# Eight adaLN weight pieces move from the loops and the attention to five stage boundaries

## The chip, the cores and the metric

The kernel runs on one core of one Trainium2 chip. The metric is the device time of one execution in microseconds (us). Five engines work on their own queues and wait for each other through semaphores: TensorE (PE) multiplies matrices into the banks of PSUM, VectorE (DVE) and ScalarE (ACT) do elementwise work, GpSimd (POOL) here only takes roots, and SyncE (SP) issues most transfers. ACT issues transfers as well.

## What is computed

Two networks run one after the other on 256 tokens of width 1024. The first has two layers; each is an FFN, a mixer (differential attention in layer 0, neighbourhood attention in layer 1) and a second FFN, on the tokens and, up to layer 1's mixer, on 256 context tokens as well. Each of the three parts is modulated by nine vectors per layer (adaLN), which come from the condition `c` by one product with a weight of 1024 x 9216:

```
for i in range(DEPTH):
    mx = (silu_c @ ada_w[i] + ada_b[i]).reshape(B, N_MOD, 1, D)
    mc = (silu_cc @ ada_w[i] + ada_b[i]).reshape(N_MOD, D)
    hx = _ffn_sublayer(hx, (mx[:, 0], mx[:, 1], mx[:, 2]), g[0], g[1], ffn_w_in[i, 0], ffn_w_out[i, 0])
    ...
    hx = hx + mx[:, 5] * _rmsnorm(yx, g[3])
    hx = _ffn_sublayer(hx, (mx[:, 6], mx[:, 7], mx[:, 8]), g[4], g[5], ffn_w_in[i, 1], ffn_w_out[i, 1])
```

`_ffn_sublayer` is `h + 0.5 * gate * rmsnorm((silu(a) * b) @ w_out)` of the modulated, normed `h`. The second network (two hybrid layers, hy0 and hy1) isn't touched by the change. All inputs are float32.

## The kernel before

The stages run in the order ffn00, da, ffn01, ffn10, na, ffn11, hy0, hy1 (`STAGES`). Activations lie transposed, as 8 chunks of 128 features by 512 columns (256 context, 256 tokens).

*Products.* Every large product is made of three matmuls per chunk (lines 915 to 917): both operands are split into a rounded high part and the rest. Weights come in blocks through two raw buffers (`wraw`, SP's queue); ACT makes the high part (`wh`, line 1602, `lead`) once PE has let go of that buffer, DVE the rest (`wl`, line 2096, `rest`), and SP loads the next block over the raw one after that. An FFN goes in two parts of 12 and 10 chunks of its inner width. Each part has a loop over the gate products (`gates`, two weight blocks in each turn, 48 matmuls of 512 columns each) and then the output product (`out_proj`, eight blocks of 36 or 30 matmuls).

*adaLN pieces.* The 2 x 9216 columns of `ada_w` are cut into 36 pieces of 512 columns, 2 MB each. For a piece ACT issues its load; PE multiplies it in 64 matmuls of 128 columns (`ada_mul`, line 820); ACT copies the result out as a row (`ada_out`, line 1564); PE transposes the row (`ada_turn`, line 830: "the turn"); DVE adds it to `mod` (`ada_add`, line 2015). There is one row, so a piece's product waits for the copy of the one before, a copy waits for the turn of the one before, and a turn for DVE's add of the one before. Before the change five pieces run ahead of ffn00; ffn00 and ffn01 carry eleven each, one in every turn of their loops; da carries four, in its steps 4, 12, 20 and 28 (`ADA_TAIL`, landing in `yT`); ffn10 carries five, in the loop of its second part (`ada_parts`). In a loop the turn of a piece stands ahead of the second block of the next turn, so the last turn of ffn00 and of ffn01 is made in the stage that carries the next piece. The loop of ffn10 has none behind it, and the turn follows at once.

*Attention.* da_heads and na_heads run in steps written out by hand: each step of PE holds one product of the projection, the scores of a later item, and the transposes and value product of earlier ones. Results go to the banks 0 and 1 in turn (`da_products`, `na_products`); a bank is used again once the engine that reads it has freed it.

*A stage boundary.* After the output product PE sums squares (line 856), spreads the root of the norm after the stage over all partitions (first spread, line 866), and then that of the norm before the next stage (second spread, line 866 again). Between the two DVE computes six small steps and GpSimd a root. After the second, DVE (`residual`) makes the next stage's input chunk by chunk: scale, add, norm, then ACT's `shift` (lines 1593 and 1594) and DVE's rest (`low`, line 2081). The first products of the next stage (`together`) take three banks at once and wait for each of the eight chunks in turn. Behind the last chunk DVE makes the rest of the second half of the next weight block (`rest_part`, line 2114).

The plan of pieces before the change:

```
        ADA_STAGES = ("ffn00", "ffn01", "ffn10")
        ADA_TAIL = [4, 12, 20, 28]
        ADA_TAIL_FIRST = 16
```

Of the kernel before, what the change touches and what calls it, by code (L numbers as in the profile page):

```python
# [14 lines left out]
P = 128  # L15
# [156 lines left out]
def build(nc, A, out, const, tab_dram, rows_dram):  # L172
    with ExitStack() as ctx:
# [51 lines left out]
        sc = ada_buf[:, 0:DC * 32].rearrange("p (k n) -> p k n", n=32)  # L225
# [25 lines left out]
        adaw = [w.rearrange("p (k n) -> p k n", k=DC) for w in adaw]  # L251
        ada_cols = [A["ada_w"][l].rearrange("(k p) n -> p k n", p=P) for l in range(LAYERS)]
# [69 lines left out]
        ada_full = sem("ada_full")  # L322
        ada_rows = sem("ada_rows")
# [256 lines left out]
        def da_products():  # L580
# [17 lines left out]
            for n in DA_STEPS:  # L598
# [9 lines left out]
                if n in ADA_TAIL:  # L608
                    take(("turn", n), None, 0)
                    take(("ada", n), None, 0)  # L610
# [8 lines left out]
        def na_products():  # L619

            plan, uses, full, turn = {}, list(GA_USES), GA["spread", 7][2], 0
            for m in range(-8, 24):
# [4 lines left out]
                uses[bank] += 1  # L627
            return plan, uses
# [4 lines left out]
        def ada_parts(st):  # L633

            return (False, True) if st == "ffn10" else (st in ADA_STAGES,) * 2
# [169 lines left out]
        def _(pe):  # L805
# [5 lines left out]
            def ada_mul(w, landed, value, o=psum[6]):  # L811
# [6 lines left out]
                for k in range(DC):  # L818
                    for j in range(4):
                        ins = mm(o[32 * j:32 * j + 32, 0:P], sc[:, k, :], w[:, k, j * P:j * P + P],  # L820
                                 start=(k == 0), stop=(k == DC - 1))
# [10 lines left out]
            def ada_next(carries):  # L832
                if carries:
                    n = tl["ada"].now()
                    before = ADA_HEAD + (len(ADA_TAIL) if tl["ada"].n > ADA_TAIL_FIRST else 0)
                    ada_mul(adaw[ADA_HEAD - 1], ada_in[ADA_HEAD - 1], n * 16 + 16 * (2 - before))
# [54 lines left out]
            def postnorm(st, c0):  # L891
# [10 lines left out]
                spread(T - c0)  # L902
                spread(T - c0)

# [60 lines left out]
            def da_heads():  # L965
# [16 lines left out]
                w = weights(1, DC, 256)  # L982

                for n in DA_STEPS:
# [75 lines left out]
                    if n in ADA_TAIL:  # L1060
                        ada_turn(ga("turn", n))
                        ada_mul(adaw[-1], ada_in[-1], 16 * (ADA_TAIL.index(n) + 1), ga("ada", n))
# [5 lines left out]
            def na_heads():  # L1068
# [17 lines left out]
                w = weights(1, DC, 256)  # L1086

                for m in NA_STEPS:
                    g, i = da_unit(m)
                    n, j = divmod(m, 2)  # L1090
                    if i is not None and m >= -5:
# [351 lines left out]
            for n in range(ADA_HEAD):  # L1443
                ada_mul(adaw[n], ada_in[n], 16)
# [7 lines left out]
            for st in run:  # L1452
                c0, streams = shape_of(st)
                if st.startswith("ffn"):
# [21 lines left out]
                    for part, kc in enumerate((F0, FC - F0)):  # L1476
                        carries = ada_parts(st)[part]
# [5 lines left out]
                        if st == "ffn10" and part == 1:  # L1483
# [73 lines left out]

# [1163 lines left out]
```

## Time and profile before

| | us |
|---|---|
| median of three runs | 2489.59 |
| lowest, highest | 2488.76, 2499.67 |
| the profiled execution: its time | 2494.8 |
| the profiled execution: its span, first to last instruction | 2492.9 |
| PE busy in it | 2341.6 (94%) |
| DVE busy | 1239.6 (50%) |
| ACT busy | 1022.9 (41%) |
| mean granted clock of PE, as a share of 2.4 GHz | 0.968 |

The profile has one row for each instruction or run of equal ones: when it starts, how long it takes, on which engine, from which line, and in brackets the idle time of the engine ahead of it and what ended that. The matmuls' ends are modelled, and rows overlap; the distance between two starts is the better measure of a step. "DVEq" and "ACTq" are the queues of DVE and ACT: the engine waited for a semaphore that the queue raised.

### The profile page before, as it was taken

The page shows a single profiled execution, that of the slowest core. Times are in us where ns is not written, and L with a number is a line of the kernel's source. Part 1 is how long each engine was busy: PE and PEld are TensorE (multiplying, and loading weights), DVE is VectorE, ACT ScalarE, POOL GpSimd, SP SyncE. Part 2 cuts the span into 40 slices and gives each one's busy share as a digit, 9 for nine tenths or more (in the row PEclk, how much of TensorE's full clock was granted, in tenths as well). Part 3 has the DMA queues.
Part 4 walks back from the last instruction along what each step waited for, and adds up shares of the span by engine and source line. Part 5 has one row for each costly group of instructions (what it writes and reads, how often), then busy time and mean ns, then how long its engine had stood idle before and what let it go on. Part 6 is the DMA issues. An engine that isn't in the chain of part 4 may idle for free.

```text
span 2492.9 us, 41414 instructions
## 1 busy us (share of the span) xinstructions
PE 2341.6 (94%) x15342; PEld 2007.9 (81%) x15342; DVE 1239.6 (50%) x1709; ACT 1022.9 (41%) x1459; POOL 33.5 (1%) x35
## 2 busy tenths in 40 slices
PE   6999999899898999998999999899789979998998
PEld 5888888777677888887888877777689979988997
DVE  4332335755656322337432336655564576856765
ACT  4332224543455332235322224543554455344543
POOL 0000000000000000000000000000000000000000
PEclk8999999999999999999999999999999999999999
DMA  9553553322214544542333643422245543214221
GB/s 305 186 177 93 170 175 94 114 90 85 85 35 135 157 142 139 168 131 72 103 87 106 193 138 95 113 79 69 68 135 169 160 139 112 69 54 138 85 69 52
DMA packets 396899, 298.16 MB, mean 120 GB/s; under 512 B 10846, under 2 KB 358756, under 8 KB 396644
## 3 DMA queue, kind: packets, MB, share of 16 engines
q1 hardware_dynamic: 363274, 231.12, 31.2%
q10 hardware_dynamic: 33498, 65.35, 7.3%
q8 instruction: 80, 1.31, 0.2%
q14 instruction: 47, 0.39, 0.1%
HBM read 295.38 MB, written 1.06 MB: 119 GB/s over the span
## 4 chain that ended last, share of the span: by engine, by line
PE 80%; DVE 10%; ACT 4%; issue 3%; DMA 1%; SPq 1%; DVEq 0%; POOL 0%; ACTq 0%; POOLq 0%
PE banks L915 23%; PE banks L916 22%; PE banks L917 22%; DVE wl L2096 3%; PE banks L1173 3%; PE banks L820 2%; ACT wh L1602 2%; DVE wl L2114 1%; PE banks L1024 1%; SPq L671 1%; PE banks L1045 1%; DMA scratch<-in_ada_w 1%; PE banks L1131 1%; PE banks L1031 0%; PE banks L1221 0%
## 5 line engine op out<-in xcount | busy, mean ns | idle before, releaser
L915 PE MATMUL banks<-uR,wh 128*128 128x512 f32 (+2 forms) x2368 | 835.7, 353 | 41.7 <-DVE uR L2081 25.7
L916 PE MATMUL banks<-uR,wh 128*128 128x512 f32 (+2 forms) x2368 | 821.2, 347 | 0.0
L917 PE MATMUL banks<-uR,wl 128*128 128x512 f32 (+2 forms) x2368 | 819.7, 346 | 0.0
L2096 DVE TENSOR_TENSOR wl<-wraw,wh 128x2048 fp32r<-128x2048 f32 (+2 forms) x214 | 453.1, 2117 | 428.0 <-ACTq L1542 423.2
L1602 ACT ACTIVATE wh<-wraw 128x2048 fp32r<-128x2048 f32 (+2 forms) x224 | 398.7, 1780 | 482.6 <-PE banks L917 450.7
L915 PEld LDWEIGHTS banks<-uR,wh 128*128 128x128 f32 (+1 forms) x2368 | 458.8, 194 | 105.0 <-issue 41.3
L917 PEld LDWEIGHTS banks<-uR,wl 128*128 128x128 f32 (+1 forms) x2368 | 458.1, 193 | 52.9
L916 PEld LDWEIGHTS banks<-uR,wh 128*128 128x128 f32 (+1 forms) x2368 | 458.8, 194 | 49.7 <-issue 0.5
L915 PE MATMUL banks<-gR,wh 128*128 128x512 f32 (+1 forms) x704 | 256.5, 364 | 4.6 <-DVEq L2002 4.5
L916 PE MATMUL banks<-gR,wh 128*128 128x512 f32 (+1 forms) x704 | 255.4, 363 | 0.0
L917 PE MATMUL banks<-gR,wl 128*128 128x512 f32 (+1 forms) x704 | 255.3, 363 | 0.0
L2639 DVE TENSOR_TENSOR half<-half,banks 128x512 f32<-128x512 f32 (+1 forms) x88 | 54.7, 622 | 400.7 <-PE banks L917 390.2
L915 PEld LDWEIGHTS banks<-gR,wh 128*128 128x128 f32 x704 | 132.9, 189 | 27.4 <-DVEq L2002 3.7
L917 PEld LDWEIGHTS banks<-gR,wl 128*128 128x128 f32 x704 | 132.9, 189 | 20.6
L916 PEld LDWEIGHTS banks<-gR,wh 128*128 128x128 f32 x704 | 132.9, 189 | 20.2
L1912 ACT ACTIVATE half<-banks 128x512 f32<-128x512 f32 (+1 forms) x88 | 47.9, 545 | 169.0 <-PE banks L917 140.6
L915 PE MATMUL banks<-wh,uR 128*128 128x256 f32 (+1 forms) x320 | 93.2, 291 | 2.2 <-DVEq L2002 2.2
L917 PE MATMUL banks<-wh,uR 128*128 128x256 f32 (+1 forms) x320 | 90.5, 283 | 0.0
L916 PE MATMUL banks<-wl,uR 128*128 128x256 f32 (+1 forms) x320 | 90.5, 283 | 0.0
L1922 ACT ACTIVATE yT<-banks 128x512 f32<-128x512 f32 (+1 forms) x32 | 17.4, 545 | 159.6 <-PE banks L917 159.6
L1593 ACT ACTIVATE uR<-yT,mod,coefA 128x256 fp32r<-128x256 f32 x88 | 52.2, 594 | 56.4 <-DVE yT L2072 56.3
L2644 DVE TENSOR_TENSOR gR<-half,gR 128x512 f32 (+1 forms) x88 | 55.1, 626 | 30.5 <-DVE wl L2096 30.5
(305 smaller groups left out, 2398.0 us busy)
## 6 DMA issues: line engine op xcount, KB each, us to landing
wraw<-in_ffn_w_in SPq DMA_DIRECT2D x176, 512.0 KB, 5.0
ada_buf<-in_ada_w ACTq DMA_DIRECT2D x27, 2048.0 KB, 8.3
wraw<-in_w_in SPq DMA_DIRECT2D x56, 512.0 KB, 4.5
wraw<-in_ffn_w_out SPq DMA_DIRECT2D x64, 384.0 KB, 4.1
wraw<-in_ffn_w_out SPq DMA_DIRECT2D x64, 320.0 KB, 3.7
wraw<-in_da_w_in SPq DMA_DIRECT2D x24, 512.0 KB, 4.5
wraw<-in_na_w_in SPq DMA_DIRECT2D x24, 512.0 KB, 4.4
yT<-in_ada_w ACTq DMA_DIRECT2D x4, 2048.0 KB, 8.4
```

Of the source, the lines that this page charges most:

```text
L671: sp.dma_start(dst, src).then_inc(w_in[s], 16)
L820: ins = mm(o[32 * j:32 * j + 32, 0:P], sc[:, k, :], w[:, k, j * P:j * P + P], start=(k == 0), stop=(k == DC - 1))
L915: mm(o, a[0], b[0], start=first, stop=False)
L916: mm(o, a[0], b[1], start=False, stop=False)
L917: return mm(o, a[1], b[0], start=False, stop=last)
L1173: ins = mm(o[:, h * P:h * P + P], a, b, start=(k == 0), stop=(k == len(parts) - 1))
L1593: A_(uR[:, 0, k, a], yT[:, k, a], ACT.Identity, **at_)
L1602: do(A_(wh[:, s, 0:n], wraw[:, s, 0:n], ACT.Copy), w_hi)
L1912: do(A_(half[:, s, 0:w], o[:, 0:w], ACT.Silu), silu_ready)
L2096: do(V.tensor_tensor(wl[:, s, 0:n], wraw[:, s, 0:n], wh[:, s, 0:n].bitcast(F32), ALU.subtract), w_lo)
L2639: do(V.tensor_tensor(half[:, s, 0:w], half[:, s, 0:w], o[:, 0:w], ALU.mult), free_a, free_b, gm_ready)
L2644: do(V.tensor_tensor(gR[:, 1, k, c0:T], half[:, s:s + 1, 0:w], gR[:, 0, k, c0:T].bitcast(F32), ALU.subtract), g_ready)
```

## The change

Eight of the 36 pieces get a new place; the others stay where they were.

- Loops: ffn10's loop carries no piece any more (`ADA_STAGES`), da carries one in place of four (`DA_PIECE = 4`), and turns stand in its steps 4 and 12 (`DA_TURNS`).
- Boundaries: `FILLS` puts two pieces at ffn00 to da, one at da to ffn01, two at ffn01 to ffn10, two at ffn10 to na and one at na to ffn11. Of two, the first stands between the spreads and the second behind the second spread; a single one stands behind the second spread.
- Loads: ACT issues them (`fill_load`) behind the loop of an FFN's second part, ahead of its output product, and behind the attention's steps in da and na. Two pieces, so two buffers: the old one in `ada_buf`, and a new one in the part of `scratch` that is the rest of the next input (chunks 1 to 7) and a chunk of `big`. Therefore DVE's `low` of chunk 1 now waits for the second piece's product. In na the buffers are parts of `ada_buf` and `probn`.
- Turns: the last piece of the loops of ffn00 and ffn01 is turned right behind the loop; that of a boundary in the first block of ffn10 and ffn11, in step 4 of da and in the new step 4 of na (`NA_TURN`), where it takes a bank in turn with the products.
- The condition vector `sc` gets a buffer of its own (`silu_c`); two coefficients of layer 1 are computed later (`coef_in(1, 2)` behind na, `coef_out(1, 2)` in ffn11).

```diff
-        ADA_STAGES = ("ffn00", "ffn01", "ffn10")
-        ADA_TAIL = [4, 12, 20, 28]
-        ADA_TAIL_FIRST = 16
+        ADA_STAGES = ("ffn00", "ffn01")
+        FILLS = {"ffn00": 2, "da": 1, "ffn01": 2, "ffn10": 2, "na": 1}
+        ADA_MID_FIRST, ADA_MID = 16, 4
+        DA_PIECE, DA_TURNS, NA_TURN = 4, (4, 12), 4
...
+        def fill_parts(st, j):
+
+            if st == "na":
+                return [(ada_buf[:, 1280:4864].rearrange("p (k n) -> p k n", k=7), 0, 7),
+                        (probn[:, 0:1, 0:ADA_N], 7, 8)]
+            if j == 0:
+                return [(adaw[ADA_HEAD - 1], 0, DC)]
+            return [(scratch[:, 9 * T:16 * T].rearrange("p (k n) -> p k n", k=7), 0, 7),
+                    (bigc[:, 10:11, 0:ADA_N], 7, 8)]
...
                 spread(T - c0)
+                to, n = run[run.index(st) + 1], FILLS.get(st, 0)
+                o, turned = (psum[0], psum[1]) if to in ("da", "na") else (psum[6], psum[7])
+                if n == 2:
+                    fill_mul(st, 0, o)
                 spread(T - c0)
+                if n == 2:
+                    ada_turn(turned)
+                if n:
+                    fill_mul(st, n - 1, o)
...
+                    if m == NA_TURN:
+                        slot, before, _ = NG["turn", m]
+                        pe.wait_ge(ga_free[slot], before)
+                        ada_turn(psum[slot])
...
-                            if s and carries:
+                            if s and (carries or first and st != run[0]):
                                 ada_turn()
...
-                        if st == "ffn10" and part == 1:
+                        if carries and part == 1:
                             ada_turn()
...
+            def fill_load(st):
+
+                for j in range(FILLS.get(st, 0)):
+                    l, c = divmod(tl["ada"].n + j, N_MOD * D // ADA_N)
+                    for dst, k0, k1 in fill_parts(st, j):
+                        act.dma_start(dst, ada_cols[l][:, k0:k1, c * ADA_N:(c + 1) * ADA_N]).then_inc(fill_in[j], 16)
...
                     last_scaled(l, sub, streams)
+                    if FILLS.get(st) == 2:
+                        ada_out(fill_bank(run[run.index(st) + 1]))
...
+                if k == 1 and FILLS.get(run[run.index(to) - 1]) == 2:
+                    dve.wait_ge(ada_full, tl["ada"].n + 2)
                 dve.wait_ge(uh_ready, tl["uh"].up())
...
                 low(to, streams, DC - 1)
                 dve.sem_inc(free, 1)
                 dve.sem_inc(free2, 1)
+                if FILLS.get(st) == 2:
+                    ada_add(psum[1] if to in ("da", "na") else psum[7])
```

PE's queue at the boundary from ffn00 to da, before: the two spreads (`identR,rootR`) and the first product of da (`uR,wh`).

```order
L866 MATMUL banks<-identR,rootR 128x128 [waits small_free1,diag_ready]
L866 MATMUL banks<-identR,rootR 128x128 x7
L866 MATMUL banks<-identR,rootR 128x128 [waits small_free0,diag_ready]
L866 MATMUL banks<-identR,rootR 128x128 x7
L915 MATMUL banks<-uR,wh 128x512 [waits u_ready,w_half,w_lo]
```

The same place now (`silu_c` is the condition, `gs` the row that is turned; a matmul of the program is two in the profile):

```order
L890 MATMUL banks<-identR,rootR 128x128 [waits small_free1,diag_ready]
L890 MATMUL banks<-identR,rootR 128x128 x7
L838 MATMUL banks<-ada_buf,silu_c 32x128 [waits ada_rows,fill_in0]
L838 MATMUL banks<-ada_buf,silu_c 32x128 x31
L890 MATMUL banks<-identR,rootR 128x128 [waits small_free0,diag_ready]
L890 MATMUL banks<-identR,rootR 128x128 x7
L848 MATMUL banks<-cst,gs 128x128 [waits ada_added,ada_rows]
L838 MATMUL banks<-scratch,silu_c 32x128 [waits ada_rows,fill_in1]
L838 MATMUL banks<-scratch,silu_c 32x128 x27
L838 MATMUL banks<-big,silu_c 32x128 x4
L947 MATMUL banks<-uR,wh 128x512 [waits u_ready,w_half,w_lo]
```

One piece has come between the spreads, and a turn and a second piece behind them.

PE's queue at the end of the loop of ffn00's second part, before: the loop's last piece, its branch, and the output product (`gR,wh`).

```order
L820 MATMUL banks<-ada_buf 32x128 [waits ada_rows,ada_in4]
L820 MATMUL banks<-ada_buf 32x128 x31
L156 REGISTER_ALU
L156 COMPARE_AND_BRANCH
L1490 MATMUL banks<-cst,t5w 5x384 [waits t5_set,small_free1,tables_in,misc_in]
L156 UNCONDITIONAL_BRANCH
L156 ISA
L841 REGISTER_ALU [waits w_lo]
L915 MATMUL banks<-gR,wh 128x512 [waits g_ready,gemm_free0]
```

And now:

```order
L838 MATMUL banks<-ada_buf,silu_c 32x128 [waits ada_rows,ada_in4]
L838 MATMUL banks<-ada_buf,silu_c 32x128 x31
L156 REGISTER_ALU
L156 COMPARE_AND_BRANCH
L848 MATMUL banks<-cst,gs 128x128 [waits ada_added,ada_rows]
L1531 MATMUL banks<-cst,t5w 5x384 [waits t5_set,small_free1,tables_in,misc_in]
L156 UNCONDITIONAL_BRANCH
L156 ISA
L865 REGISTER_ALU [waits w_lo]
L947 MATMUL banks<-gR,wh 128x512 [waits g_ready,gemm_free0]
```

The turn of the loop's last piece (L848) has come between the loop and the output product; it waits for ACT's copy of the row (`ada_rows`).

ACT's queue at the same place now, from the copy of the loop's last row to the first split of the output product's weights:

```order
L1615 ACTIVATE gs<-banks 128x128 [waits ada_turned]
L1581 REGISTER_ALU
L156 REGISTER_ALU [waits act_step]
L156 COMPARE_AND_BRANCH
L1604 DMA ada_buf<-in_ada_w 128x8x512
L1604 DMA scratch<-in_ada_w 128x7x512
L1604 DMA big<-in_ada_w 128x512
L1653 ACTIVATE wh<-wraw 128x1280 [waits w_in0,gemm_full]
```

The three transfers of two pieces are new there; before, the split followed the branch.

## Rows read from the trace of the kernel before

**Rows 1.** The page's first part: busy time of each engine, share, instructions.

```profile
PE 2341.6 (94%) x15342; PEld 2007.9 (81%) x15342; DVE 1239.6 (50%) x1709; ACT 1022.9 (41%) x1459; POOL 33.5 (1%) x35
```

**Rows 2.** ACT timeline (start, length, what): Silu every second block, ffn10, first part, then second.

```profile
1245.75 0.60 ACT L1912 ACTIVATE half<-banks 128x512 f32<-128x512 f32 x1 [2.76 <-DVEq L2002]
...
1267.51 0.60 ACT L1912 ACTIVATE half<-banks 128x512 f32<-128x512 f32 x1 [2.76 <-DVEq L2002]
...
1424.32 0.60 ACT L1912 ACTIVATE half<-banks 128x512 f32<-128x512 f32 x1 [4.33 <-PE banks L917]
...
1448.33 0.60 ACT L1912 ACTIVATE half<-banks 128x512 f32<-128x512 f32 x1 [4.33 <-PE banks L917]
```

**Rows 3.** PE timeline at the end of the loop of ffn10's second part.

```profile
1488.60 1.95 PE L820 MATMUL banks<-ada_buf 128*32 128x128 f32 x64
1492.10 0.33 PE L830 MATMUL banks<-cst,gs 128*128 128x128 f32 x1 [1.54 <-ACTq L1542]
1492.49 0.47 PE L915 MATMUL banks<-gR,wh 128*128 128x512 f32 x1
```

**Rows 4.** PE timeline, da, step 20: turn, then the product behind the piece.

```profile
651.12 0.27 PE L830 MATMUL banks<-cst,gs 128*128 128x128 f32 x1
...
653.21 0.39 PE L915 MATMUL banks<-wh,uR 128*128 128x256 f32 x1
```

**Rows 5.** DVE timeline, da, step 28 and the next.

```profile
694.15 0.16 DVE L2015 TENSOR_TENSOR mod<-mod,banks 128x8 f32<-128x8 f32 x1 [2.46 <-PE banks L830]
694.56 1.23 DVE L2238 TENSOR_REDUCE negm<-banks 128x2 f32<-128x1024 f32 x1 [0.24 <-DVE mod L2015]
```

**Rows 6.** PE timeline, ffn00 to da: second spread, first product, first product of the last chunk.

```profile
446.20 1.46 PE L866 MATMUL banks<-identR,rootR 128*128 128x128 f32 x8 [3.67 <-DVEq L2002]
451.99 0.77 PE L915 MATMUL banks<-uR,wh 128*128 128x512 f32 x1 [4.33 <-DVE uR L2081]
...
468.73 0.39 PE L915 MATMUL banks<-uR,wh 128*128 128x512 f32 x1
```

**Rows 7.** DVE timeline at the same boundary: `low` of chunks 1 and 7.

```profile
453.55 0.69 DVE L2081 TENSOR_TENSOR uR<-yT,uR 128x512 fp32r<-128x512 f32 x1
...
467.43 0.69 DVE L2081 TENSOR_TENSOR uR<-yT,uR 128x512 fp32r<-128x512 f32 x1 [1.28 <-ACT yT L1594]
```

**Rows 8.** PE timeline: first products of ffn01, na and ffn11, and ffn11's next weights.

```profile
769.66 0.76 PE L915 MATMUL banks<-uR,wh 128*128 128x512 f32 x1 [4.10 <-DVE uR L2081]
...
1564.91 0.76 PE L915 MATMUL banks<-uR,wh 128*128 128x512 f32 x1 [3.80 <-DVE uR L2081]
...
1813.95 0.55 PE L915 MATMUL banks<-uR,wh 128*128 128x256 f32 x1 [2.27 <-DVE uR L2081]
...
1830.82 0.38 PE L915 MATMUL banks<-uR,wh 128*128 128x256 f32 x1 [2.93 <-DVEq L2002]
```

**Rows 9.** Windows (us, each engine's busy time, PE's clock, DMA share, GB/s): ffn00 to da.

```profile
442.60:446.10 3.50, 0.00 (x0) 0.00 (x0) 2.66 (x10) 0.00 (x0) 1.01 (x1) 1.00 0.59 196
...
452.00:456.80 4.80, 4.80 (x11) 3.77 (x12) 4.80 (x9) 3.81 (x9) 0.00 (x0) 0.50 0.01 3
```

**Rows 10.** PE timeline ahead of ffn00: a piece at the half clock.

```profile
46.77 3.64 PE L820 MATMUL banks<-ada_buf 128*32 128x128 f32 x64 [0.41 <-DMA ada_buf<-in_ada_w]
```

**Rows 11.** DMA issues (size, median us to landing): 1444 to 1448, then 1493 to 1496.

```profile
ada_buf<-in_ada_w ACTq DMA_DIRECT2D x1, 2048.0 KB, 8.2
wraw<-in_ffn_w_in SPq DMA_DIRECT2D x2, 512.0 KB, 9.0
...
wraw<-in_ffn_w_out SPq DMA_DIRECT2D x2, 320.0 KB, 3.5
```

**Rows 12.** ACT timeline, ffn10's last output product: split of its fourth block.

```profile
1506.37 1.28 ACT L1602 ACTIVATE wh<-wraw 128x1280 fp32r<-128x1280 f32 x1 [2.85 <-PE banks L917]
```

**Rows 13.** DVE timeline at the same place: rest of that block.

```profile
1507.81 1.49 DVE L2096 TENSOR_TENSOR wl<-wraw,wh 128x1280 fp32r<-128x1280 f32 x1 [0.67 <-ACTq L1542]
```

**Rows 14.** DVE timeline, na, step 4: copy that empties the step's bank.

```profile
1637.63 0.42 DVE L2341 COPY big<-banks 128x256 f32<-128x256 f32 x1
```

More of the change, by code:

```diff
@@ L251, in build @@
         adaw = [w.rearrange("p (k n) -> p k n", k=DC) for w in adaw]
+        adak = [[w[:, k, :] for k in range(DC)] for w in adaw]
         ada_cols = [A["ada_w"][l].rearrange("(k p) n -> p k n", p=P) for l in range(LAYERS)]
@@ L322, in build @@
         ada_full = sem("ada_full")
+        fill_in = [sem(f"fill_in{j}") for j in range(2)]
         ada_rows = sem("ada_rows")
@@ L627, in na_products @@
                 uses[bank] += 1
+                if m == NA_TURN:
+                    bank = turn % 2
+                    turn += 1
+                    plan["turn", m] = (bank, uses[bank], full)
+                    uses[bank] += 1
             return plan, uses
@@ L631, in build, with chunks_of @@
         SC0, TR0 = 32, 32
-        def ada_parts(st):
-            return (False, True) if st == "ffn10" else (st in ADA_STAGES,) * 2
+        def fill_parts(st, j):
[6 more added lines that the diff above has]
+                    (bigc[:, 10:11, 0:ADA_N], 7, 8)]
+        def chunks_of(parts):
+            return [dst[:, k - k0, :] for dst, k0, k1 in parts for k in range(k0, k1)]
         SIZES = []
@@ L834, in ada_next, with fill_mul @@
                     n = tl["ada"].now()
-                    before = ADA_HEAD + (len(ADA_TAIL) if tl["ada"].n > ADA_TAIL_FIRST else 0)
-                    ada_mul(adaw[ADA_HEAD - 1], ada_in[ADA_HEAD - 1], n * 16 + 16 * (2 - before))
+                    before = ADA_HEAD + (ADA_MID if tl["ada"].n > ADA_MID_FIRST else 0)
+                    ada_mul(adak[ADA_HEAD - 1], ada_in[ADA_HEAD - 1], n * 16 + 16 * (2 - before))
+            fills = [Tally() for j in range(2)]
+            def fill_mul(st, j, o):
+                parts = fill_parts(st, j)
+                ada_mul(chunks_of(parts), fill_in[j], fills[j].up(16 * len(parts)), o)
             def bank(pool, frees):
@@ L1476, in _ @@
                     for part, kc in enumerate((F0, FC - F0)):
-                        carries = ada_parts(st)[part]
+                        carries = st in ADA_STAGES
                         ada = [(tl["ada"], 1), (tl["adat"], 1)] if carries else []
@@ L1556, in ada_load, with fill_bank @@
                     act.dma_start(adaw[ADA_HEAD - 1], ada_cols[l][:, :, bass.ds(i * ADA_N + c * ADA_N, ADA_N)]).then_inc(ada_in[ADA_HEAD - 1], 16)
+            def fill_load(st):
[3 more added lines that the diff above has]
+                        act.dma_start(dst, ada_cols[l][:, k0:k1, c * ADA_N:(c + 1) * ADA_N]).then_inc(fill_in[j], 16)
+            def fill_bank(to):
+                return psum[0] if to in ("da", "na") else psum[6]
             def ada_out(o=psum[6], *free):
@@ L1898, in _ @@
                         ada_out()
+                    elif FILLS.get(run[run.index(st) - 1]):
+                        ada_out(fill_bank(st))
                 if st.startswith("ffn"):
@@ L1902, in _ @@
                     for part, kc in enumerate((F0, FC - F0)):
-                        carries = ada_parts(st)[part]
+                        carries = st in ADA_STAGES
                         ada, n0 = [(tl["ada"], 1)] if carries else [], tl["ada"].n
@@ L1918, in _ @@
                                 ada_out()
+                        if part == 1:
+                            fill_load(st)
                         if part == 0:
@@ L2336, in na_heads @@
                         tables(n + 3)
+                    if m == NA_TURN:
+                        slot = NG["turn", m][0]
+                        ada_add(psum[slot], ga_free[slot])
                     if i is not None:
@@ L2628, in _ @@
                     w = T - c0
+                    if st != run[0] and st not in ADA_STAGES:
+                        ada_add()
                     for part, kc in enumerate((F0, FC - F0)):
-                        ada = [(tl["ada"], 1)] if ada_parts(st)[part] else []
+                        ada = [(tl["ada"], 1)] if st in ADA_STAGES else []
                         with repeat(dve, kc // 2, (gemm, 4), (own, 6 + len(ada)), (tl["silu"], 2), (tl["gh"], 2),
@@ L2649, in _ @@
                                 rest_next()
+                    if st in ADA_STAGES:
+                        ada_add()
                     if st == "ffn00":
@@ L2660, in _ @@
                     elif st == "ffn10":
-                        ada_add()
                         coef_out(1, 1)
-                        coef_in(1, 2)
+                    elif st == "ffn11":
                         coef_out(1, 2)
@@ L2678, in _ @@
                         na_heads()
+                        coef_in(1, 2)
                     def copied(k):
```

36 lines of the change are left out of this document (19 added, 17 removed).

## Prediction

> **What bounds the kernel now.** The page's first part is read first: TensorE (PE) is busy for 94% of the span, VectorE (DVE) for 50%, ScalarE (ACT) for 41% [rows 1]. So an edit is worth what it takes out of PE's queue, plus or minus what it does to PE's few waits. Next come the ACT and PE timelines of the stretches that the change touches. In the FFN loops PE never waits: the loop's period is its matmuls and nothing else [rows 2]. PE waits at the stage boundaries, for a chain of small DVE, GpSimd and ACT steps: at the first boundary 3.67 us before the second spread (L866) and 4.33 us before the next stage's first product (L915) [rows 6]; at three of the others it waits 2.27 to 4.10 us ahead of that product [rows 8], and ffn01 to ffn10 repeats the first to within 0.2 us. So the same 64 matmuls cost their full length in a loop and perhaps nothing in a wait.
>
> **The change part by part.** The sum is made against the profiled execution (2494.8 us, span 2492.9); the median of the three runs is 2489.6, which is 5.2 lower, and the difference that I find is taken off both.
>
> *The loop of ffn10, second part.* Two weight blocks take 1267.51 - 1245.75 = 21.76 us in the first part, which carries no piece, and 1448.33 - 1424.32 = 24.01 in the second, which does [rows 2]. A piece with its turn thus costs 2.25 us. Five turns of the loop lose it: **-11.2**. Nothing else is late there: the first part shows the bare loop at 21.76.
>
> *The end of that loop.* PE ran the last piece from 1488.60, waited 1.54 us for ACT to copy the row out, turned it, and went on at 1492.49 [rows 3]. Of these 3.89 us the piece is 1.95, which is counted above; the turn with its wait is 1.94: **-1.9**.
>
> *The attention da.* Steps 12, 20 and 28 lose their piece, 20 and 28 their turn. At step 20 PE went from the turn (651.12) straight through the piece to the next product (653.21): 2.09 us without a gap [rows 4]. Step 12 keeps its turn and loses the piece, 1.95. In step 28 PE is not the bound: DVE stood idle for 2.46 us until that step's turn, added it at 694.15, and only then took the next maximum (L2238, 694.56), on which ACT and PE wait [rows 5]. The maximum can move up by these 2.46 + 0.41 at most, and needs PE's scores, so I take 1.9, about the piece itself. Bounds: step 28 may give nothing, or piece and turn whole. **-5.95**, between -4.0 and -6.2.
>
> *New turns behind the loops of ffn00 and ffn01.* Both now end as the loop of ffn10 did, with a turn for which PE must wait until ACT has copied the row. The price is that of [rows 3], 1.94 each, and the output product behind it is bound by PE: **+3.9**.
>
> *Single turns elsewhere.* One stands in the first block of ffn10: at most 2.25 - 1.95 = **+0.3**. The one in ffn11 comes ahead of a wait of 2.93 us for the next weights [rows 8] and costs nothing. The one in na's step 4 takes up a bank, so that step 5's product must take the bank that step 4 has just filled: DVE empties it at 1637.63 [rows 14], about when that product began (1638.0), and DVE's add now comes ahead of that copy. **+0.5**, from 0.3 to 1.0.
>
> *The pieces in the waits.* A piece takes 1.95 us at the full clock [rows 3] and 3.64 at the half [rows 10]. At ffn00 to da the first goes into the 3.67 us ahead of the second spread: it fits at either. The second follows that spread (end 447.66), behind a turn of some 0.4: done at 450.0, or 451.8 at the half clock, just ahead of the first product at 451.99 [rows 6]. The DVE step that now waits for this piece (low, chunk 1, which overwrites its landing buffer) starts at 453.55 [rows 7], so it is still covered by 1.7. Queued behind it on DVE are the other chunks, which PE needs one by one. At da to ffn01 and na to ffn11 the only piece follows the second spread, into 4.10 and 2.27 us [rows 8]. ACT copies the first piece's row in a stretch in which it has no other work [rows 9]. I cost the eight at **0**; at the half clock the one at na to ffn11 would run 1.4 over.
>
> *The clock.* After these waits the granted clock is 0.50, the 1.2 GHz level, for the next 4.8 us [rows 9]. That loses little: chunks come from DVE every 2.3 us ((467.43 - 453.55) / 6), PE needs 2.0 for one (nine matmuls of 21.76 / 96 us), and it has nearly caught up by the last, which it starts at 468.73 where DVE ended it at 468.12 [rows 6, 7]. So a PE that stayed at 2.4 GHz could gain some 0.5 here, and by the same reading 0.4 at each of the two boundaries like it and 0.8 at na to ffn11; ffn10 to na is already at DVE's pace. About 2.0 at most, nothing at least. The pieces fill half of the two waits (4.3 of 8.0 us), so I take a third: **-0.7**.
>
> *The transfers.* ACT now issues two pieces (4 MB) at once behind the loops of ffn00, ffn01 and ffn10. SP's load of the output product's fourth block is issued just after and meets them. In a loop a piece lands 8.2 us after its issue, and the 512 KB loads issued 0.8 us after it land 9.0 us after theirs, where the 320 KB ones alone take 3.5 [rows 11]: the later loads come in behind the piece, at about 2.5 us for each further MB. So 8.2 + 2.1 x 2.5 + 0.6 x 2.5 = about 15 us from ACT's issue, which follows the last gate product by about 3 (a split and a copy on ACT): landed at +18.1. In ffn10 PE is through three blocks of 6.8 us (30 matmuls) at +20.5, and ACT's split (1.28) and DVE's rest (1.49) need 2.9 ahead of that [rows 12, 13]: due at +17.6. Late by **+0.5**, 0 to 3. In ffn00 and ffn01 the new turn has PE 3.8 later, and the load has 3 us to spare. da and na load one piece each, with no such load near.
>
> The Trainium skill has a rule on this (DMA: Bandwidth & Descriptors, "Queues, rings and completion order"): each DMA engine goes round the queues that have work, a packet from each. By that rule the block's load would not wait for the 4 MB, and the 0.5 would fall away; the landing of 9.0 us behind a piece [rows 11] speaks for a wait, so I keep it.
>
> *Sum:* -11.2 - 1.9 - 5.95 + 3.9 + 0.3 + 0.5 + 0 - 0.7 + 0.5 = **-14.6**: 2480.2 for a profiled execution, **2475.0** for the median.
>
> **The rivals.** *A: the pieces also keep the clock.* PE stays at 2.4 GHz through the boundaries, all 2.0 are got, and the load is not late: 1.3 + 0.5 more, 2473.2. For it speaks that the clock is still 1.00 during the first wait [rows 9], so that it fell only after that; against it that some 2 us of idle time remain right ahead of the products.
> The Trainium skill puts it so (TensorE: Matmul & The Clock Gate, "What's actually happening"): "the default state is throttled, and activity releases the throttle". By that rule A holds if the pieces count as activity; the clock of 1.00 in the first wait and 0.50 after both agrees with that, and what the pieces do is not shown.
>
> *B: the waits give part of it back.* If the clock is at the half level in the second wait, a turn and a piece take 4.1 us; with ACT's copy or DVE's add a little later than I read, each of the three double boundaries loses 1.5 in the DVE chain (and the 0.7 is gone), and na to ffn11 its 1.4: +6.6, 2481.6. For it: the half clock is granted exactly there. Against it: the 1.7 us of cover.
>
> *C: slower.* The load behind the 4 MB comes much later. If two pieces and the block move at half the rate read above, they take 30 us, so that the block lands 15 late in ffn10 and 12 late in ffn00 and ffn01: +39, 2514. It turns the result into a loss once the three stalls add up to 15, that is at some 21 us in place of 15. Against it: no row shows that rate.
>
> *D: it does not do what it says.* The order of PE's queue shows every piece at its new place, and the loop of ffn10 without one; what is left is that the attention gives nothing back, as its chain of ACT and DVE would take the bound: 5 less gained, 2480.
>
> **How the numbers follow.** Forecast 0.54, A 0.17, B 0.17, C 0.06, D 0.06. A measurement of this kernel can tell about 0.5% from no change, which is 12.4 us: 2477.1. The forecast lies 2.1 inside it, and given its open terms (attention, clock, transfers, each about 1) I give 0.85 of it to "faster", the rest to "within"; A is faster, B and D are within, C is slower but for 0.01: faster 0.63, within 0.32, slower 0.05. The range leaves out C and the far ends of A and B: 2470.5 to 2483.
>
> **What would show it.** In the profile after, ffn10's second part should run at 21.76 us for two blocks; PE should wait about 1.5 us ahead of a turn at the ends of ffn00 and ffn01; the pieces at the boundaries should last 1.95 us, with the second ended some 2 us ahead of the first product, and the chunks of DVE still 2.3 us apart. B shows as DVE idle ahead of its second low step, C as PE waiting in the fourth block of an output product, A as a granted clock of 1.00 through the boundary. I am wrong if the boundary grew from the first spread to the last chunk, or if step 28 of the attention gave back nothing.

## The result and the profile after

The changed kernel took 2482.39 us (median of eight runs, 2480.53 to 2487.12), the kernel before 2495.43 beside it (2488.76 to 2499.67): ratio 0.9952 with a 95% interval of 0.9939 to 0.9965, so 12.0 us less, between 8.7 and 15.2. That is 0.48% faster, just inside the 0.5% named with the prediction; two later comparisons on the same kernel gave 0.9938 [0.9921, 0.9955] and 0.9941 [0.9927, 0.9955]. One execution of the first of these took 4612 us, at the full granted clock and for a reason that no record shows; it is left out of that ratio, and the others lie between 2475 and 2487 us. The profiled execution took 2487.12 us, its span is 2485.3, against 2492.9 before.

Part 1 of the page after, to be held against [rows 1]: TensorE's share went from 94 to 95%, on the same number of matmuls. Part 5 shows where its waits went: ahead of the first matmul of the products (L947 now, L915 before) PE stands idle for 26.7 us, where the page before has 41.7.

```profile
PE 2353.5 (95%) x15342; PEld 2014.2 (81%) x15342; DVE 1238.6 (50%) x1709; ACT 1022.2 (41%) x1459; POOL 33.6 (1%) x35
...
L947 PE MATMUL banks<-uR,wh 128*128 128x512 f32 (+2 forms) x2368 | 836.3, 353 | 26.7 <-DVE uR L2134 10.1
```

The loop of ffn10, ACT timeline as in [rows 2]; the first two rows lie in the first part, the last two in the second:

```profile
1239.79 0.60 ACT L1958 ACTIVATE half<-banks 128x512 f32<-128x512 f32 x1 [2.76 <-DVEq L2053]
...
1261.55 0.60 ACT L1958 ACTIVATE half<-banks 128x512 f32<-128x512 f32 x1 [2.76 <-DVEq L2053]
...
1413.87 0.60 ACT L1958 ACTIVATE half<-banks 128x512 f32<-128x512 f32 x1 [2.76 <-DVEq L2053]
...
1435.63 0.60 ACT L1958 ACTIVATE half<-banks 128x512 f32<-128x512 f32 x1 [2.76 <-DVEq L2053]
```

Both parts now take 21.76 us for two blocks: the second part's 24.01 is gone.

PE timeline at the end of ffn00's loop, as in [rows 3], and then at the boundary ffn00 to da, as in [rows 6]:

```profile
377.39 1.95 PE L838 MATMUL banks<-ada_buf,silu_c 128*32 128x128 f32 x64
380.89 0.33 PE L848 MATMUL banks<-cst,gs 128*128 128x128 f32 x1 [1.54 <-ACTq L1583]
...
442.45 1.11 PE L890 MATMUL banks<-identR,rootR 128*128 128x128 f32 x8
443.49 1.95 PE L838 MATMUL banks<-ada_buf,silu_c 128*32 128x128 f32 x64
447.23 1.11 PE L890 MATMUL banks<-identR,rootR 128*128 128x128 f32 x8 [1.79 <-DVEq L2053]
448.17 0.30 PE L848 MATMUL banks<-cst,gs 128*128 128x128 f32 x1
448.40 2.86 PE L838 MATMUL banks<-scratch,silu_c 128*32 128x128 f32 x56
451.01 0.68 PE L838 MATMUL banks<-big,silu_c 128*32 128x128 f32 x8
453.00 0.47 PE L947 MATMUL banks<-uR,wh 128*128 128x512 f32 x1 [1.31 <-DVE uR L2134]
```

The new turn waits 1.54 us for ACT's copy, to the hundredth what ffn10's waited before. At the boundary both pieces lie inside the old waits: PE still waits 1.79 us for the second spread (3.67 before) and 1.31 for the first product (4.33 before). That product starts 5.77 us after the second spread, and 451.99 - 446.20 = 5.79 before. The DVE step that waits for the second piece (`low` of chunk 1, [rows 7]) starts 454.57 - 447.23 = 7.34 us after the spread, without an idle time ahead of it, and 453.55 - 446.20 = 7.35 before:

```profile
454.57 0.69 DVE L2134 TENSOR_TENSOR uR<-yT,uR 128x512 fp32r<-128x512 f32 x1
```

So neither PE's nor DVE's chain became longer there.

DVE timeline in da, step 28 (the row answers to the second of [rows 5]): the wait of 2.46 us for the turn is gone, 0.28 is left. The maximum starts 685.42 - 447.23 = 238.19 us after the second spread, where it was 694.56 - 446.20 = 248.36.

```profile
685.42 1.22 DVE L2293 TENSOR_REDUCE negm<-banks 128x2 f32<-128x1024 f32 x1 [0.28 <-PE banks L1058]
```

These 10.2 us are more than the pieces. A part may be the clock: of the last 16 us ahead of that step 13.7 ran at half in the kernel before, and 6.8 after. The row is the window of before; PE was busy for 12.16 us of it, and for only 3.7 of the 7.4 us ahead of it, at 1.00.

```profile
678.90:692.60 13.70, 12.16 (x48) 8.87 (x47) 8.49 (x20) 6.47 (x17) 1.01 (x1) 0.50 0.00 0
```

The windows of the boundary (columns as in [rows 9]; the clock is the third number from the end): PE had 1.00 until 448.80, 0.50 (the 1.2 GHz level) for 3.40 us, and 1.00 again.

```profile
447.20:448.80 1.60, 1.57 (x25) 1.45 (x29) 1.54 (x3) 0.00 (x0) 0.00 (x0) 1.00 0.65 227
448.80:452.20 3.40, 2.89 (x60) 2.43 (x48) 2.87 (x6) 2.22 (x5) 0.00 (x0) 0.50 0.02 5
452.20:457.00 4.80, 3.98 (x16) 3.04 (x17) 4.80 (x9) 3.91 (x8) 0.00 (x0) 1.00 0.02 5
```

Before, with PE idle in both waits, one stretch held the half clock three times as long (a window of the kernel before):

```profile
446.80:457.00 10.20, 5.87 (x17) 4.66 (x17) 9.66 (x17) 7.05 (x14) 0.00 (x0) 0.50 0.04 12
```

One row of the kernel after is a new stall, ffn10's second output product (PE, ACT, DVE timelines): the split of the fourth block waits for its load, and PE waits 1.23 us for the rest.

```profile
1492.17 1.27 ACT L1653 ACTIVATE wh<-wraw 128x1280 fp32r<-128x1280 f32 x1 [7.58 <-DMA wraw<-in_ffn_w_out]
...
1493.60 1.49 DVE L2149 TENSOR_TENSOR wl<-wraw,wh 128x1280 fp32r<-128x1280 f32 x1 [5.62 <-ACTq L1583]
...
1495.21 0.50 PE L947 MATMUL banks<-gR,wh 128*128 128x512 f32 x1 [1.23 <-DVEq L2053]
```

The rows show the edits of the loops, of da and of the first boundary where they should be. Yet the two profiles differ by 7.6 us of span, and by 17.6 up to the boundary ffn10 to na: some 10 us were lost again behind it, in na (+4.5), hy0 (+1.8) and hy1 (+3.7). The code of hy0 and hy1 is the same in both kernels. That is what the first runs were for.

### The profile page after: what moved, and what is told of

Read it like the earlier page. It is cut to its first block, busy times and chain, and to the rows that moved or that the text cites. A ratio compares the mean times of both kernels' runs of the same rounds, so it can differ in the third digit from the quotient of the medians.

```text
span 2485.3 us, 41372 instructions
## 1 busy us (share of the span) xinstructions
PE 2353.5 (95%) x15342; PEld 2014.2 (81%) x15342; DVE 1238.6 (50%) x1709; ACT 1022.2 (41%) x1459; POOL 33.6 (1%) x35
## 4 chain that ended last, share of the span: by engine, by line
PE 79%; DVE 11%; ACT 4%; issue 3%; DMA 1%; SPq 1%; DVEq 0%; POOL 0%; ACTq 0%; POOLq 0%
PE banks L947 22%; PE banks L948 22%; PE banks L949 22%; DVE wl L2149 3%; PE banks L1214 3%; ACT wh L1653 2%; PE banks L838 2%; DVE wl L2167 1%; SPq L689 1%; DVE yT L2244 1%; PE banks L1058 1%; DMA ada_buf<-in_ada_w 1%; PE banks L880 1%; DVE uR L2134 1%; DVE hT L2249 1%
## 5 line engine op out<-in xcount | busy, mean ns | idle before, releaser
L947 PE MATMUL banks<-uR,wh 128*128 128x512 f32 (+2 forms) x2368 | 836.3, 353 | 26.7 <-DVE uR L2134 10.1
L947 PEld LDWEIGHTS banks<-uR,wh 128*128 128x128 f32 (+1 forms) x2368 | 458.5, 194 | 96.9 <-issue 25.4
L947 PE MATMUL banks<-gR,wh 128*128 128x512 f32 (+1 forms) x704 | 256.3, 364 | 4.6 <-DVEq L2053 4.5
L947 PEld LDWEIGHTS banks<-gR,wh 128*128 128x128 f32 x704 | 132.8, 189 | 27.4 <-DVEq L2053 5.4
L947 PE MATMUL banks<-wh,uR 128*128 128x256 f32 (+1 forms) x320 | 93.8, 293 | 2.5 <-DVEq L2053 2.5
L1214 PEld LDWEIGHTS banks<-scratch 128*128 128x128 f32 x560 | 66.5, 192 | 4.6 <-issue 2.3
```

What stands on the lines that cost most here:

```text
L947: mm(o, a[0], b[0], start=first, stop=False)
L1214: ins = mm(o[:, h * P:h * P + P], a, b, start=(k == 0), stop=(k == len(parts) - 1))
```

## The experiments

**Both kernels again.**

> The changed kernel, unedited, a second profile. Between the first two profiles the stages that the change touches gained about 18 us up to the boundary ffn10 to na, and some 10 us were lost again in na, hy0 and hy1, in stretches of granted clock 0.50 that lay in other places. Theory (the clock's half stretches fall by chance of the execution): total about 12 us under before; hy0 and hy1, whose code the change does not touch, are within 2 us of before's second profile or differ in the other direction. Rival (the change itself drives the clock down later): na again 3 to 5 us longer than before's and hy0 with hy1 again 4 to 6 us longer.

> The kernel before, unedited, a second profile: ratio 1.000, interval within 0.3 %. Theory (chance): the lengths of na, hy0 and hy1 differ from those of the first profile by as much (2 to 5 us) as the changed kernel's did. Rival (cause in the change): they repeat within 1 us.

Measured: 0.9938 [0.9921, 0.9955] for the changed kernel, 1.0006 [0.9994, 1.0019] for the one before, whose 24 reference runs in that comparison have a median of 2495.39 (2489.91 to 2502.30). I cut each trace into stages, from the start of the second spread of one boundary to that of the next (for ffn00 from the start of the span; hy1 ends with the last DVE instruction, 3.6 us before the span does), and added up the time at the half clock in each. In us, half clock in brackets:

| profile | da | ffn10 | na | hy0 | hy1 |
|---|---|---|---|---|---|
| before | 317.7 [31] | 392.6 [13] | 251.4 [23] | 229.4 [21] | 230.1 [24] |
| before2 | 316.9 [34] | 394.0 [15] | 253.2 [31] | 226.8 [14] | 233.2 [27] |
| after | 309.1 [21] | 380.8 [4] | 255.9 [31] | 231.3 [26] | 233.8 [30] |
| after2 | 307.7 [24] | 380.7 [3] | 251.0 [14] | 229.2 [21] | 233.8 [30] |

Between two profiles of one kernel a stage moves by up to 5 us (in the kernel before na by +1.8, hy0 by -2.6, hy1 by +3.1), and its length goes with its time at the half clock: na 251.0 with 14 us of it, 255.9 with 31. The windows of hy1 in before and in after show it in one number: the same 1648 matmuls keep PE busy for 218.42 us at a mean clock of 0.95, and for 222.25 at 0.94.

```profile
2259.30:2489.40 230.10, 218.42 (x1648) 201.93 (x1648) 151.89 (x242) 104.28 (x161) 6.69 (x5) 0.95 0.23 73
```

```profile
2248.00:2481.80 233.80, 222.25 (x1648) 205.67 (x1648) 151.80 (x242) 104.28 (x161) 6.68 (x5) 0.94 0.24 71
```

For na this settles it: 251.0 in the second profile of the same kernel, so the 4.5 us were not the change's. For hy0 with hy1 it does not: 462.9 us again, against 459.5 and 460.1 before, which lies between the 2 us of the one theory and the 4 to 6 of the other. In the kernel before each of the two moved, and their sum repeated within 0.6 us.

**The two gains, each taken alone.** In the kernel before, ffn10's pieces and then three of da's are left out:

```diff
-        ADA_STAGES = ("ffn00", "ffn01", "ffn10")
+        ADA_STAGES = ("ffn00", "ffn01")
-            return (False, True) if st == "ffn10" else (st in ADA_STAGES,) * 2
+            return (st in ADA_STAGES,) * 2
...
-        ADA_TAIL = [4, 12, 20, 28]      (the second kernel)
+        ADA_TAIL = [4]
```

> The kernel before without the five adaLN pieces of ffn10's loop and without the turn at its end (left out, not moved: layer 1's last modulation columns are wrong). Theory (the terms of the forecast): ffn10's loop 5 x 2.25 = 11.2 us shorter, its end 1.9 us shorter, together 13.1 us, and the total shows it, within 3 us for the clock. Rival (what leaves the loops is given back in later stages by a lower clock): stage shorter by 13 us, total shorter by 6 us or less.

> The kernel before without the adaLN pieces and turns of steps 12, 20 and 28 of the differential attention (left out, not moved; the loads of the later pieces keep their addresses, and some modulation columns are wrong). Theory: 5.95 us shorter (1.95 + 2.09 + 1.9), in the stage and in the total. Rival (the attention waits for something else and gives the pieces nothing): 0 to 1.5 us.

Measured: ffn10 took 379.37 us, 13.6 less than the mean of the three profiles with its code unchanged (392.60, 393.97, 392.44; expected 13.1). The total fell by 11.7 us (0.9953 [0.9935, 0.9971], so 7.2 to 16.2). da took 310.85, 6.6 less than in the other three (317.68, 316.94, 317.74; expected 5.95), and the total fell by 4.7 (0.9981 [0.9972, 0.9990], so 2.5 to 7.0). By the medians both terms reach the end of the kernel, and the rivals (6 or less, 1.5 or less) lie outside the intervals. The one profile without ffn10's pieces shows less: its span is only 4.1 us under that of before, as hy0 with hy1 took 468.3 us in it, with 58 us at the half clock. So a single execution can give back much of the gain in later stages, and the seven runs of this kernel lie far apart (2477.4 to 2491.5).

**What the moved pieces cost.** The changed kernel with seven of the eight left out:

```diff
-        FILLS = {"ffn00": 2, "da": 1, "ffn01": 2, "ffn10": 2, "na": 1}
-        ADA_MID_FIRST, ADA_MID = 16, 4
-        DA_PIECE, DA_TURNS, NA_TURN = 4, (4, 12), 4
+        FILLS = {"da": 1}
+        ADA_MID_FIRST, ADA_MID = 16, 2
+        DA_PIECE, DA_TURNS, NA_TURN = 4, (4, 12), None
...
-                        if carries and part == 1:
-                            ada_turn()
```

> The changed kernel without seven of its eight moved pieces (the two each at the ends of ffn00, ffn01 and ffn10 and the one at the end of na are left out with their loads and turns, the turns behind the loops of ffn00 and ffn01 among them; the piece at the end of da stays; part of the modulation is wrong). Theory (the waits hide the pieces, only turns and a transfer cost): against the changed kernel ffn00 and ffn01 each 1.9 us shorter (no turn behind the loop), ffn10 1.2 us shorter (no transfer beside the fourth block's load), na 0.6 us shorter (no turn at step 4), and the boundaries themselves 0 to 1 us longer (PE cold again); total 4 to 5 us less. Rival (the pieces give back part of the gain in the waits): the boundaries are shorter too, by 1 us or more each, total 9 us or more less. Rival (the pieces keep PE's clock up for the stages behind them): total the same or higher, with more half clock at the starts of da, ffn10 and na.

Measured: 2477.49 us, 4.9 under the changed kernel's 2482.39, but in another comparison; by the ratios, 0.9930 [0.9912, 0.9948] against 0.9938 to 0.9952, it is 2 to 5.5 us, which these intervals do not resolve. So the stages have to tell. The first product of da, ffn01, ffn10 and na starts 5.77 to 5.79 us after the second spread in all the profiles that I made, with a piece in the wait and without one. The products of the first three banks end 24.8, 24.5 and 25.2 us after that spread at da, ffn01 and ffn10 without the pieces (ffn01 keeps its one), 24.4 to 24.7 in the two profiles of the kernel before, and 24.4 in every profile of the changed kernel: the pieces gain 0 to 0.8 us there. At na to ffn11 the piece, at the half clock in part, runs over: the first product starts 4.62 us after the spread in all three profiles of the changed kernel and 3.38 without the piece. The stage's first products end at the same 14 us all the same (13.7 to 14.4 with the piece, 14.1 to 14.5 without). So the pieces cost nothing in the waits, and what dropping them gives is the turns and the transfer: ffn00 shorter by 1.1, ffn01 by 1.8, ffn10 by 0.9. The first rival falls, as no boundary into da, ffn01, ffn10 or na became shorter. Of the second the sign came, 10 to 14 us of half clock at the starts of da, ffn10 and na again, but not the price: ffn10 is shorter even so, da (309.8) and na (251.7) lie among the values of the changed kernel, and the total is not higher.

**The costs that are left, each removed alone.**

```diff
 late:
-                        if carries and part == 1:
-                            ada_turn()
...
-                        out_proj(g2, c0, kc, P, DC, g_ready, g0)
+                        if carries and part == 1:
+                            out_proj(g2, c0, kc, P, 4, g_ready, g0)
+                            ada_turn()
+                            out_proj(g2, c0, kc, P, 4, g_ready, g0)
 split:
-                            fill_load(st)
+                            fill_load(st, (0,))
...
+                        if k == 3:
+                            fill_load(st, (1,))
```

> The changed kernel with the turns behind the loops of ffn00 and ffn01 moved into the output product, behind its fourth block, where the row that the turn reads has been ready for 25 us. Theory: the turn waits for ScalarE's copy (1.54 of its 1.94 us) only because it stands right behind the piece; ffn00 and ffn01 each 1.4 to 1.6 us shorter than in the changed kernel. Rival (the time is bound by what comes next, the loads of the output weights): 0 to 0.5 us each.

> The changed kernel with the second load of the pair (2 MB) issued behind the fourth chunk of the output product and no longer together with the first. Theory: in ffn10 the fourth block's weights land with 2 MB ahead of them instead of 4 MB, PE's wait of 1.22 us there goes, the gap is under 0.1 us; ffn00 and ffn01 unchanged; no new wait of the second piece at the boundary. Rival (the load is late for another reason, the time at which its slot is free): the wait of 1.2 us stays.

Of these two there is one execution each (2481.96 and 2476.76 us), so only the stages are read. Measured, late: ffn00 445.86 us against 447.0 to 447.8 in the profiles with the turn behind the loop, ffn01 402.63 against 404.4 to 404.8: 1.5 and 1.9 less. The PE timeline has the small product (L1529) right behind the piece, and the turn later, without a wait:

```profile
377.71 1.95 PE L838 MATMUL banks<-ada_buf,silu_c 128*32 128x128 f32 x64
379.60 0.81 PE L1529 MATMUL banks<-cst,t5w 33*5 33x384 f32 x2
...
407.48 0.39 PE L949 MATMUL banks<-gR,wl 128*128 128x512 f32 x1
407.71 0.27 PE L848 MATMUL banks<-cst,gs 128*128 128x128 f32 x1
407.74 0.48 PE L947 MATMUL banks<-gR,wh 128*128 128x512 f32 x1
```

Measured, split: ffn10 took 379.26 us against 380.7 to 380.9, so 1.5 less, and PE's wait is gone. Of the next two fences the first shows the changed kernel's loads of that block on SP's queue, issued from 1477.9 to 1479 us, the second the same loads in split, with the one piece ahead of them (size, median us to landing):

```profile
wraw<-in_ffn_w_out SPq DMA_DIRECT2D x2, 320.0 KB, 11.4
```

```profile
ada_buf<-in_ada_w ACTq DMA_DIRECT2D x1, 2048.0 KB, 8.2
wraw<-in_ffn_w_out SPq DMA_DIRECT2D x2, 320.0 KB, 7.4
```

With 4 MB in flight the block's halves land after 11.4 us in the median, with 2 MB after 7.4, with none after 3.5 [rows 11]: the load was late for the bytes beside it, and not for the time at which its buffer became free, as the rival had it.

**Both together, and na's turn moved** from step 4 to step 25.

```diff
-        DA_PIECE, DA_TURNS, NA_TURN = 4, (4, 12), 4
+        DA_PIECE, DA_TURNS, NA_TURN = 4, (4, 12), 25
```

> The changed kernel with three edits: the turns behind the loops of ffn00 and ffn01 within the output product, the second load later, and the turn in the neighbourhood attention at step 25, behind the last product of the units, instead of at step 4. Theory: 3.0 + 1.2 + 0.6 = 4.8 us under the changed kernel by the stage lengths, some 18 us under before. Rival (each is taken up by another wait): 0 to 1.5 us under the changed kernel.

> The changed kernel, unedited, a third profile and a third ratio. By the stage lengths of the profiles so far (means of those kernels that have a stage's code unchanged) the change is worth about 14 us: ratio 0.9943; the first two ratios were 0.9952 and 0.9938. Theory (the terms hold, na and the hybrids vary by the clock alone): ratio 0.993 to 0.996, da 308 to 310, ffn10 380.7, hy0 and hy1 together anywhere between 459 and 468 us. Rival (the hybrids are longer because of the change): 463 us or more again.

> The version with the late turns, the second load later and the turn at step 25, once more beside the changed kernel on the same chip. Theory: 4.8 us under the changed kernel, ratio to before 0.9925; its first ratio was 0.9934 with an interval of 0.0033, the changed kernel's 0.9938 beside other runs. Rival (no gain): the same median as the changed kernel within 1 us.

Measured: the stage lengths keep their gains (ffn00 445.95 and 445.81, ffn01 402.59 and 402.88, ffn10 379.27 and 379.29), 4.8 us in sum. The totals do not show it: 0.9934 [0.9917, 0.9950] and 0.9940 [0.9925, 0.9954]. In the second comparison, side by side, the medians were 2481.74 and the changed kernel's 2482.33 (0.9941 [0.9927, 0.9955]), which is what the rival had forecast. na, 251.35 and then 255.44, gives no reading of its turn. By its stages this version is shorter; I can't show that it is faster.

The third profile of the changed kernel has hy0 with hy1 at 464.6 us; the rival of that run (463 or more again) holds. My theory (anywhere between 459 and 468) allows this value too, but not that the kernel comes back to 462.9 to 465.0 each time. The other kernels, though: 460.8 in split, 460.9 and 460.8 in the two of best and 463.1 in late, which have all the pieces; 460.0 and 468.3 in the kernel before without da's three pieces and without ffn10's five, 466.2 in the changed kernel without the seven.

**Does the hybrids' length hang on when they start?**

```diff
                 dve.wait_ge(root_ready, tl["root"].up())
+                if to == "hy0":
+                    for _ in range(6):           (12 in the second kernel)
+                        do(V.tensor_copy(rootR[:, 0, 0:nt], stat[:, 1, old:old + nt]))
                 two_parts(old, nt)
```

> The changed kernel with six repeated copies on VectorE (0.2 us each, 1.2 in sum) ahead of the last spread before hy0, so that hy0 starts 1.2 us later and is otherwise the same. Three profiles of the changed kernel have hy0 with hy1 at 462.9 to 465.0 us, two of before 459.5 and 460.1. Theory (the length hangs on where the half clock happens to fall against the program): hy0 with hy1, from spread to end, move by 2 us or more either way. Rival (it goes with the change): 463 to 465 again.

> The same with twelve copies, 2.4 us. Theory: hy0 with hy1 differ from delayA's and from the changed kernel's by 2 us or more in one of the two. Rival: 463 to 465 in both.

Measured, one execution each: 464.4 and 464.8. A start 1.2 or 2.4 us later changes nothing; the theory fell in both. So of 460 to 468 us for the same code, the changed kernel has 462.9 to 465.0 in five profiles (the two delayed ones among them), and why the half clock is granted for 51 to 57 us there, and for 41 to 45 in the two of before, stays open. The pieces alone do not set it, since split and best have them and 460.8 (with 50 us at the half clock).

## Why the prediction was right or wrong

**The number, 2475.0: wrong by 7.4 us, and most of it is the base.** The failing step is the one in which "the difference that I find is taken off both" the profile and the median. The median of the three runs, 2489.59, was a low draw: all eight runs of that comparison have 2495.43, the 24 later ones 2495.39, and two of the three lie below all of these 24. That is 5.8 of the 7.4. Taken off the profiled execution (2494.8) the same sum gave 2480.2. The rest, 1.6, is the gain: 14.6 forecast, 13.0 between the two medians, 12.0, 15.5 and 14.7 by the three ratios. That the gain came so near is in part luck. In the profiles da gave 2.3 us more than its term, while ffn11 and the hybrids, which the sum left at nothing, took 1.0 and 4.6 more; the rows of the table below add up to 10.8. The second failing step is therefore that the sum put ffn11 and the hybrids at nothing, where they took 5.6 us in these profiles, with more time at the half clock; why the hybrids do so stays open. The time lies in the range, near its upper end. "Faster by over 0.5%" was the likeliest case with 2.1 us to spare, too little for terms with an uncertainty of that size: the first comparison came out at 0.48%, the later two at 0.62 and 0.59%.

**Term by term.** The means are over all profiles in which the stage's code is the same:

| term | forecast | measured |
|---|---|---|
| ffn10: loop -11.2, its end -1.9, first-block turn +0.3, transfer +0.5 | -12.3 | -12.2 (393.0 to 380.8) |
| da: three steps | -5.95 | -8.2 (317.5 to 309.3); the steps alone -6.6 |
| turn behind the loop, ffn00 | +1.94 | +1.6 (445.8 to 447.4) |
| turn behind the loop, ffn01 | +1.94 | +2.0 (402.6 to 404.6) |
| na: turn in step 4 | +0.5 | +0.4 (251.9 to 252.3), with 6 us between profiles |
| ffn11 | 0 | +1.0 (218.2 to 219.2), with 4 us between profiles |
| hy0 with hy1 | 0 | +4.6 (459.8 in two of before, 464.4 in five after) |

- *Loop, loop end, turns.* These held: 21.76 us for two blocks, 1.54 us ahead of each new turn. That ffn10's row agrees to 0.1 is two misses that cancel: its pieces and turn, taken alone, gave 13.6 instead of 13.1, and the transfer cost 1.5 instead of 0.5.
- *The attention.* The term was too small. The row of step 28 shows that DVE's wait of 2.46 us went, as read, and the pieces taken alone give 6.6. The rest comes with less half clock in da (21 to 32 us instead of 31 to 34), a few tenths of it at the boundary and most in the attention. That the clock is its cause is not shown: with the three pieces alone left out da had 38 us at the half clock and was 6.6 shorter all the same, so the pieces may be worth more than 6.6.
- *Pieces in the waits.* Held at 0. Counted from the start of the second spread the second piece ended at 451.69 - 447.23 = 4.46 us, inside the forecast of 3.8 to 5.6 (450.0 and 451.8 less 446.20), and ahead of the product by 1.31. The one at na to ffn11 did run over, by 1.24 us where the prediction had 1.4 for the half clock, and cost nothing. Rival B's place was right, as part of that piece ran at 0.50, but the cover was there: DVE's low step did not wait.
- *The clock.* -0.7 was about right: 0 to 0.3 at each of da, ffn01 and ffn10 against the two profiles of before. Rival A, with 1.00 throughout, did not come. The half clock shrank to a third at the first boundary and gave little: DVE sets the pace of the chunks, which came every (468.44 - 454.57) / 6 = 2.3 us as before. What I had missed is that the clock varies, in stages far from the change, by more than all the small terms together. A sentence of the Trainium skill bears on this (TensorE: Matmul & The Clock Gate, "What's actually happening"): what the gate looks at runs free of the kernel's start, so that the point of transition differs from run to run. na agrees, at 249.8 to 255.9 us in seven profiles of one code. hy1 agrees in part: 230.1 and 233.2 in the two profiles of the kernel before, but 233.3 to 233.9 in all six of the changed kernel, with the late turns and the delays counted in.
- *The transfers.* The place held, the size did not: 1.2 us of wait (1.5 in the stage) for a term of 0.5, in its range of 0 to 3. The landing itself was close: the block's second half was there 15.5 us after ACT's first issue, for some 15 forecast. C's rate, 30 us, was not seen. The load did not come in behind the pieces, though, as the working had it: its first half landed after 9.5 us, while ACT's second load, issued before it, took 14.3, so the queues were served side by side. That is the rule that I weighed (Trainium skill, DMA: Bandwidth & Descriptors, "Queues, rings and completion order"), by which each DMA engine takes turns between the queues that have work. What I drew from it, that the 0.5 would then fall away, was wrong: side by side was not free, 11.4 against 3.5.

## What to carry to other kernels

Work moved out of a full engine's queue gives back its own length, measured between two like loops in the trace; where it lands in a wait that a chain on another engine sets, it can cost nothing, as here, and the price hides in the small steps around it: here a turn right behind the piece whose copy it needs (1.54 us) and a load that meets the moved bytes (1.2 us), both undone, by the lengths of their stages, by moving a line. Before a forecast of half a per cent, measure how far one kernel's own runs and its untouched stages lie apart: here the gain came out within 2 us, and the base was 6 off. Let the half of the kernel that the change does not touch be the control in every comparison of two traces.

## What the runs showed of the hardware that was not expected

- The time of untouched code goes with the granted clock: hy0 with hy1 took 459.5 to 468.3 us with 41 to 58 us at the half clock. Yet one kernel tends to repeat its own value (462.9 to 465.0 in five profiles), and a start 1.2 or 2.4 us later did not move it.
- Two pieces in the two waits of a boundary shortened the half clock around the first products of da and of ffn10 from 10.2 us, in the four profiles of before and its two variants, to 3.4 in 17 of 18 cases and 6.8 in one; one piece, ahead of ffn01, to 3.4 or 6.8.
- 320 KB loads beside 2 MB and 4 MB from the other queue landed after 7.4 and 11.4 us, alone after 3.5.
